# Attention's parameters loaded ahead of the page gathers, the pieces of a head group's end further apart, and four buffers each for the late keys and values

## What was changed

Three edits, in the functions shown above.

**Parameters.** The three parameter loads and the broadcast query of sample 1 move from the start of attention on SP into the mixer's `sp_out`, ahead of the two stores of states. Their tiles get fixed places in memory that is free by then (the first half of `mixT`). VectorE's block is split: the lambda tail, which needs ScalarE's exponential, goes to step 4.

**Pieces of a group's end.** Combine moves from +1 to +2, squares from +4 to +5, mean and root from +5 to +6, scale from +7 to +9, turn from +8 to +10, store from +9 to +11. The root waits in addition for the scaling of the group before.

**Late buffers.** Four buffers for late keys and four for late values. The first request is for keys 50 to 53 and values 48 to 51, then key T + 4 and value T + 4.

```diff
+        g.late.vL = [at("l_vb%d" % j, [128, 4, 512], BF16, g.buf_at + 16384 + 4096 * j) for j in range(4)]
...
             sp.wait_ge(s_hf, 1)
+            sp.dma_start(out=g.qbc1[:], in_=AP(g.qscr.tensor, 512, [[0, 128], [1, 512]])).then_inc(g.s_qb1, 16)
+            sp.dma_start(out=g.lv[:].rearrange("p a b -> p (a b)"), in_=AP(g.lamv.tensor, 0, [[0, 128], [1, 256]])).then_inc(g.s_apar, 16)
+            sp.dma_start(out=g.late.gs[:], in_=AP(g.gsub.tensor, 0, [[0, 128], [1, 128]])).then_inc(g.s_apar, 16)
+            sp.dma_start(out=g.late.m8[:], in_=g.mask8).then_inc(g.s_apar, 16)
             sp.dma_start(out=g.o_h, in_=gl[:, 2]).then_inc(s_out, 16)
...
-        self.kL = [at("l_kt%d" % j, [128, 4, 512], F32, g.low_at + 8192 * j) for j in range(3)]
-        self.vL = [at("l_vb%d" % j, [128, 4, 512], BF16, g.low_at + 24576 + 4096 * j) for j in range(2)]
+        self.kL = [at("l_kt%d" % j, [128, 4, 512], F32, g.low_at + 8192 * j) for j in range(4)]
...
-        return self.g.kt[T % 4] if T < 50 else self.kL[(T - 50) % 3]
+        return self.g.kt[T % 4] if T < 50 else self.kL[(T - 50) % 4]
...
-        return self.vL[T % 2]
+        return self.vL[T % 4]
...
-        g.pool.wait_ge(g.k_red, T - 3 if T < 53 else T - 2)
+        g.pool.wait_ge(g.k_red, T - 3)
...
-        g.pool.wait_ge(g.v_done, T - 1)
+        g.pool.wait_ge(g.v_done, T - 3)
...
-            if m - 8 in last_m:
-                USES.append(("turn", last_m.index(m - 8), 0))
+            if m - 10 in last_m:
+                USES.append(("turn", last_m.index(m - 10), 0))
...
             dve.reduce_sum(out=lam[:, 2:3], in_=lv[:, 2, :], axis=AX.X).then_inc(s_lam, 1)
+            od.up(dve.memset(coef[:], 0.0))
+            dve_own(dve.tensor_tensor(out=prs[:, :], in0=g.qsf[:, :], in1=g.ksf[:, :], op=ALU.mult))
+            dve.reduce_sum(out=sself[:, 0, :], in_=prs[:, :].rearrange("p (a d) -> p a d", d=64), axis=AX.X)._wait_ge(od.h, od.n).then_inc(s_slf, 1)
+            dve.wait_ge(s_slf, 1)
+
+        def dve_lambda():
             dve.wait_ge(s_lex, 1)
...
-            for s_ in (1, 2):
-                sp.dma_start(out=qbc[s_ % 2][:], in_=AP(g.qscr.tensor, s_ * 512, [[0, 128], [1, 512]])).then_inc(s_qb[s_ % 2], 16)
+            sp.dma_start(out=qbc[0][:], in_=AP(g.qscr.tensor, 2 * 512, [[0, 128], [1, 512]])).then_inc(s_qb[0], 16)
...
-                if m - 8 in last_m:
-                    pe_turn(last_m.index(m - 8), ob, 128)
+                if m - 10 in last_m:
+                    pe_turn(last_m.index(m - 10), ob, 128)
...
-                if m - 4 in last_m:
-                    act_squares(last_m.index(m - 4), of_[last_m.index(m - 4) % 2], 128)
-                if m - 9 in last_m:
-                    act_store(last_m.index(m - 9))
+                if m - 5 in last_m:
+                    act_squares(last_m.index(m - 5), of_[last_m.index(m - 5) % 2], 128)
+                if m - 11 in last_m:
+                    act_store(last_m.index(m - 11))
...
+            if x:
+                pool.wait_ge(s_ob, x)
             pool.tensor_tensor(out=ss[:n, 2, :], in0=ss[:n, 1, :], in1=half[:n, :], op=ALU.pow)._wait_ge(s_ms, x + 1).then_inc(s_rt, 1)
...
-                if m - 1 in last_m:
-                    dve_combine(last_m.index(m - 1))
-                if m - 5 in last_m:
-                    dve_mean(last_m.index(m - 5), 128)
-                if m - 7 in last_m:
-                    dve_scale(last_m.index(m - 7), of_[last_m.index(m - 7) % 2], ob, 128)
+                if m == 4:
+                    dve_lambda()
+                if m - 2 in last_m:
+                    dve_combine(last_m.index(m - 2))
+                if m - 6 in last_m:
+                    dve_mean(last_m.index(m - 6), 128)
+                if m - 9 in last_m:
+                    dve_scale(last_m.index(m - 9), of_[last_m.index(m - 9) % 2], ob, 128)
...
-                if m - 5 in last_m:
-                    pool_root(last_m.index(m - 5), 128)
+                if m - 6 in last_m:
+                    pool_root(last_m.index(m - 6), 128)
...
-            for T in (50, 51, 52):
+            for T in (50, 51, 52, 53):
                 late.gather_k(T)
-            for T in (48, 49):
+            for T in (48, 49, 50, 51):
                 late.gather_v(T)
...
-                    if x == x_ + 1 and T + 3 < 64:
-                        late.gather_k(T + 3)
+                    if x == x_ + 1 and T + 4 < 64:
+                        late.gather_k(T + 4)
                 for T, x_ in late.V_UP.items():
-                    if x == x_ + 1 and T + 2 < 64:
-                        late.gather_v(T + 2)
+                    if x == x_ + 1 and T + 4 < 64:
+                        late.gather_v(T + 4)
```

More of the change, by code:

```diff
@@ L1042, in __init__ @@
         assert o + 1648 <= g.col_at + 5184
+        self.vL = []
         self.psb = g.pso.bitcast(BF16)[:, :]
     def kbuf(self, T):
-        return self.g.kt[T % 4] if T < 50 else self.kL[(T - 50) % 3]
+        return self.g.kt[T % 4] if T < 50 else self.kL[(T - 50) % 4]
     def vbuf(self, T):
-        return self.vL[T % 2]
+        return self.vL[T % 4]
     def exps(self, T):
@@ L1075, in attn_stage @@
         F = lambda name, shape, dt=F32: g.sb(name, shape, dt, st_)
-        lv = F("lv", [128, 4, 64])
+        lv = g.lv
         lam = F("lam", [128, 8])
@@ L1088, in attn_stage @@
         kt_, vb_, pE = g.kt, g.vb, g.pE
-        qbc = [F("s_qbc%d" % j, [128, 512]) for j in range(2)]
+        qbc = [F("s_qbc0", [128, 512]), g.qbc1]
         prs = F("s_prs", [NSC, 512])
         vall = F("s_vall", [128, 512])
-        late = g.late = Late(g)
+        late = g.late
         gs, ss, half, m8, pick, zz, sself, coef, osm = late.gs, late.ss, late.half, late.m8, late.pick, late.zz, late.sself, late.coef, late.osm
@@ L1097, in attn_stage @@
         osb = [F("osb%d" % j, [128, 8, 129]) for j in range(2)]
-        s_par, s_lam, s_lex = (g.sem("a_" + k) for k in ("par", "lam", "lex"))
+        s_par, s_lam, s_lex = g.s_apar, g.sem("a_lam"), g.sem("a_lex")
         s_qk, s_ex, s_av, s_osb = (g.sem("a_" + k) for k in ("qk", "ex", "av", "osb"))
@@ L1103, in attn_stage @@
         s_sx, s_v = g.s_sx, g.v_done
-        s_qb = [g.sem("a_qb%d" % j) for j in range(2)]
+        s_qb = [g.sem("a_qb0"), g.s_qb1]
         s_pp = g.sem("a_pp")
@@ L1142, in dve_own @@
             return od.up(ins)
-        def sp_params():
-            sp.dma_start(out=lv[:].rearrange("p a b -> p (a b)"), in_=AP(g.lamv.tensor, 0, [[0, 128], [1, 256]])).then_inc(s_par, 16)
-            sp.dma_start(out=gs[:], in_=AP(g.gsub.tensor, 0, [[0, 128], [1, 128]])).then_inc(s_par, 16)
-            sp.dma_start(out=m8[:], in_=g.mask8).then_inc(s_par, 16)
         def dve_params():
@@ L1162, in dve_params @@
             dve_own(dve.tensor_scalar(out=zz[:, 4, :].rearrange("p (h c) -> p h c", c=2)[:, :, 1], in0=zz[:, 4, :].rearrange("p (h c) -> p h c", c=2)[:, :, 1], scalar1=lam[:, 0:1], scalar2=-1.0, op0=ALU.mult, op1=ALU.mult))
-            od.up(dve.memset(coef[:], 0.0))
-            dve_own(dve.tensor_tensor(out=prs[:, :], in0=g.qsf[:, :], in1=g.ksf[:, :], op=ALU.mult))
-            dve.reduce_sum(out=sself[:, 0, :], in_=prs[:, :].rearrange("p (a d) -> p a d", d=64), axis=AX.X)._wait_ge(od.h, od.n).then_inc(s_slf, 1)
-            dve.wait_ge(s_slf, 1)
         def act_lambda():
@@ L1402, in pool_prompt @@
                 pool_samples(m)
-                if m - 5 in last_m:
-                    pool_root(last_m.index(m - 5), 128)
+                if m - 6 in last_m:
+                    pool_root(last_m.index(m - 6), 128)
             pool_root(15, 128)
-        sp_params(), sp_samples()
+        sp_samples()
         dve_params(), dve_prompt()
@@ L2001, in build_program @@
             g.pso = g.ps("s_pso", [128, 512], F32)
+            g.s_qb1, g.s_apar = g.sem("a_qb1"), g.sem("a_par")
+            g.late = Late(g)
+            g.lv = g.nc.alloc_sbuf_tensor_at("lv", [128, 4, 64], F32, offset=g.low_at)
+            g.qbc1 = g.nc.alloc_sbuf_tensor_at("s_qbc1", [128, 512], F32, offset=g.low_at + 12320)
             ssm_stage(g)
```

## The computation

```
hn = rmsnorm(x) ; q, k, v, u = split(hn @ w_in)          # 1024 -> 2048 columns
q, k: rotary on the first quarter of each 64-wide part
o = softmax(q1 k1) v - lam * softmax(q2 k2) v            # 4 heads, two maps each, causal
lam = exp(sum(lq1*lk1)) - exp(sum(lq2*lk2)) + lambda_init
o = rmsnorm(o, subln_g) * (1 - lambda_init)              # per head
z = state-space mixer(u)                                 # complex scan, gelu, gate w_glu
x = x + concat(o, z) @ w_o
x = x + (silu(conv3(h_a)) * h_g) @ w_down,  h = rmsnorm(x) @ w_up   # 2 x 2816 columns
y = rmsnorm(x)
```

## The kernel as it stood

| | |
|---|---|
| median of the runs | 1282.7 us (three, 1276.87 to 1295.03) |
| the profiled execution | 1281.88 us, span of its slowest core 1280.3 us |
| spans of the cores in it | 1257.2 to 1280.3 us |
| busy in the span | TensorE 78%, VectorE 64%, ScalarE 45%, GpSimd 30% |
| GpSimd's DMA queue (q0) | 133.22 MB, 49.1% of 16 engines' span |
| SP's DMA queue (q1) | 63.56 MB, 15.9% |

### Its profile

The page is one execution under the profiler, slowest core; times in us unless marked ns, Lnnn a source line. Parts: engine busy times, 40 slices in busy tenths (PEclk is TensorE's granted clock), DMA queues, the critical chain, the costliest instruction groups (busy, mean ns, idle before and its releaser), DMA issues.

```text
span 1280.3 us, 19001 instructions; the slowest of 8 cores (1257.2 to 1280.3 us)
## 1 busy us (share of the span) xinstructions
PE 1002.0 (78%) x6248; PEld 516.0 (40%) x6248; DVE 823.7 (64%) x1226; ACT 575.9 (45%) x1196; POOL 378.0 (30%) x343
## 2 busy tenths in 40 slices
PE   2568879264744677776779879788999999999998
PEld 0233434132422344443435445344555555444443
DVE  2796778855744868777875868676676666522222
ACT  1345556743433577676775225233445443311111
POOL 4122333536551343343410026875111210000000
PEclk9678899568877686788799889898999999999999
DMA  8744674559359798787946795989533996322331
GB/s 160 195 150 147 196 242 166 150 89 157 104 116 207 192 221 192 169 198 188 214 122 206 199 253 141 212 189 189 93 60 70 160 169 105 85 99 101 117 111 51
DMA packets 63694, 197.99 MB, mean 155 GB/s; under 512 B 10816, under 2 KB 21696, under 8 KB 54896
## 3 DMA queue, kind: packets, MB, share of 16 engines
q0 software_dynamic: 29520, 133.22, 49.1%
q1 hardware_dynamic: 34080, 63.56, 15.9%
HBM read 233.27 MB, written 29.62 MB: 205 GB/s over the span
## 4 chain that ended last, share of the span: by engine, by line
PE 42%; DVE 20%; issue 14%; DMA 12%; POOL 5%; ACT 3%; SPq 3%; another core or an unknown queue 0%; DVEq 0%; ACTq 0%; POOLq 0%
PE opx L1878 13%; PE opx L1785 6%; PE optr L1790 5%; PE opx L1790 4%; PE fpa L1785 3%; DVE s_kt L141 3%; PE opx L1643 3%; DMA l_vb<-cache_v,s_idx 3%; DVE l_sc L142 2%; DMA kt_early<-cache_k,s_idx 2%; PE psO L1276 2%; DMA raw_cs<-c_re 2%; DMA z_v<-cache_v,s_idx 2%; DMA wup<-w_up 2%; DMA s_qbc<-qscr 1%
## 5 line engine op out<-in xcount | busy, mean ns | idle before, releaser
L1878 PE MATMUL opx<-wdb,mT 128*128 128x512 bf16 (+1 forms) x748 | 161.7, 379 | 1.7 <-DVE cbuf L1834 1.7
L1326 ACT ACTIVATE eE<-psS 128x512 bf16<-128x512 f32 (+3 forms) x320 | 149.8, 538 | 26.9 <-PE psS L1264 18.4
L1276 PE MATMUL psO<-vA,eE 128*128 128x129 bf16 x1088 | 117.9, 251 | 43.3 <-ACT eE L1326 37.2
L1785 PE MATMUL opx<-hn2T,wup 128*128 128x412 bf16 (+1 forms) x584 | 117.9, 345 | 1.3 <-DMA wup<-w_up 1.1
L1276 PEld LDWEIGHTS psO<-vA,eE 128*128 128x128 bf16 x1088 | 81.2, 112 | 85.8 <-issue 82.7
L1804 ACT ACTIVATE cbuf<-opx,f_cvb,f_cvw 128x410 f32<-128x410 f32 (+1 forms) x73 | 50.6, 693 | 140.4 <-PE opx L1785 135.0
L1878 PEld LDWEIGHTS opx<-wdb,mT 128*128 128x128 bf16 (+1 forms) x748 | 72.5, 97 | 90.8 <-issue 2.5
L1790 PE MATMUL opx<-hn2T,wup 128*128 128x410 bf16 (+1 forms) x448 | 87.3, 337 | 0.0
L1790 PE MATMUL optr<-hn2T,wup 128*128 128x410 bf16 (+1 forms) x432 | 85.0, 339 | 0.0
L116 POOL DMA_INDIRECT s_kt<-cache_k,s_idx x34 | 44.8, 1318 | 124.1 <-DVE l_sc L142 120.3
L1830 DVE SCALAR_TENSOR_TENSOR cbuf<-opx,f_cvw,cbuf 128x410 f32<-128x410 f32 (+1 forms) x73 | 46.8, 641 | 52.6 <-ACT cbuf L1804 52.3
(11 more groups left out here) (327 smaller groups left out, 1890.0 us busy)
## 6 DMA issues: line engine op xcount, KB each, us to landing
wup<-w_up POOLq DMA_DIRECT2D x38, 512.0 KB, 9.2
xt<-xp SPq DMA_DIRECT2D x16, 512.0 KB, 7.6
oxt<-xp SPq DMA_DIRECT2D x16, 512.0 KB, 7.2
xscr<-oxt SPq DMA_DIRECT2D x16, 512.0 KB, 4.3
dxt<-xscr SPq DMA_DIRECT2D x16, 512.0 KB, 3.7
o_yp<-dxt SPq DMA_DIRECT2D x16, 512.0 KB, 2.6
wdb<-w_down POOLq DMA_DIRECT2D x22, 256.0 KB, 11.8
winb<-w_in POOLq DMA_DIRECT2D x4, 1024.0 KB, 15.1
```

The costliest lines, as they stand in the source:

```text
L1276: a = pe.matmul(accO(i), lhsT=eE[(2 * m + c) % 4][:, qt * 128:(qt + 1) * 128], rhs=vA[:, kb, h, :], start=first, stop=(kb == 4 * QB + qt), ...
L1326: act.activation(out=eE[i % 4][:, qlo:512], in_=bank["qk", m, c][:, qlo:512], func=AF.Exp, scale=0.125)._wait_ge(s_qk, i + 1).then_inc(s_e ...
L1785: m = pe.matmul(pa[x % 3][:, :nb + 2], lhsT=wup[0][WBUF[sn]][:, kc, k * 128:(k + 1) * 128], rhs=hn2T[:, kc, c0:c0 + nb + 2], start=(kc == ...
L1878: m = pe.matmul(px[i % 2][:n, hf, :], lhsT=mT[:, fc, c0:c0 + n], rhs=wdb[:, fc, hf * 512:(hf + 1) * 512], start=(fc == 0), stop=(fc == NFC ...
```

## Measured

Change in run time: -3.3%.

The changed kernel takes **1244.6 us** (median of 4 runs, 1236.3 at the fastest) against 1283.4 for the kernel before, run beside it. The ratio is 0.9667, with a 95% interval of 0.9567 to 0.9766: by it 42.7 us less (30 to 56), where 45.7 were forecast and 1236 us as the time. The medians differ by 38.8; one of the four runs was in a slow state of the chip (1331 us), and the ratio leaves it out. Timed again later, the same kernel gave 0.9653 (0.9588 to 0.9718).

The account below looks back on a forecast made before the run. The prediction took the up-projection as bound by TensorE with holes and attention by a ring through several engines. Its terms, 13.7 + 14 + 18 = 45.7 us off 1281.9, gave 1236 us, range 1213 to 1259.

Parts of the forecast that it names:

- Part 1: Start of attention: parameters and query loaded ahead of the gathers end VectorE's waits; 13.7 us, between 9 and 15.
- key 20: Attention's start: its gather lands no earlier but is wanted 14.7 us sooner; cost 0 to 5 us, 1 taken.
- Part 2: Attention's group ends: pieces further apart give TensorE two more steps before its turn; 14 us, bounds 0 to 24.3.
- the ring: Attention: the stage was said to be bound by a ring through several engines, TensorE busy 212.0 of 298 us.
- Rival C: Attention: VectorE binds at once, nothing from Part 2 and half from Part 3; 1259 us, chance 0.08.
- Part 3: Up-projection: four buffers for late keys and values remove value waits, less new weight waits; 18 us, 9 to 24.
- 5.9 was put: Up-projection: TensorE's time at 1.2 GHz behind long value waits, 1.7 us at one and 5.9 in all.
- The margin of the weights: Up-projection: weights of step 24 land at 829, wanted at 833; step 32 at 855, wanted at 856; 6 us new waits.
- never idle from 756: Up-projection: the DMA queue, working without a gap from 756, could be done at 885, last value wanted at 895.
- Rival A: Weight waits replace value waits and the group chain moves along; Parts 2 and 3 give 5 and 9; 1254, chance 0.17.
- Rival B: Attention: granted clock rises from 0.79 to 0.86, TensorE's work takes 17 us less; 1219 us, chance 0.15.
- Rival D: Attention: the clock falls in its products, at 0.60 the kernel is slower, 1302 us; chance 0.05.

Follow-up runs that it names:

- p14_all: Changed kernel plus wider group-end distances, weights requested ahead of the step's product and gathers, and GpSimd's root ahead of its step's gathers; 0.9470 of before, 1223.6 us.
- p12_wider_slab: Changed kernel with group-end pieces one or two steps later again and up-projection weights requested ahead of the step's product and gathers; 0.9616 of the kernel before.
- p2_spacing: Kernel before with only the later steps for the pieces of a group's end, including the root's extra wait; ratio 0.9887.
- p4_turn_only: Kernel before with only TensorE's turn (+8 to +10) and ScalarE's store (+9 to +11) moved; ratio 0.9995.

## Review

### Why the prediction was right, and where it was not

**The time.** 1244.6 lies 8.6 us above the forecast and inside the range. Two of its three parts stand; the mechanism of the other is refuted by the runs, and that its 14 us fit the measured time is luck.

**Part 1: right in mechanism and size.** 13.7 forecast, 11.2 to 14.0 by the stage with this edit alone and 0.89% or 11.4 us by the times. VectorE's wait for the mask, 13.3 us as a mean of the cores, is gone. The 1 us put aside for key 20 didn't come: VectorE waits for no key in the attention of the changed kernel. VectorE's chain from its block through keys 16 and 17, combine and sum is what is late next, 16.1 us long against the 16.7 forecast. In the trace of before, sixteen loads of 64 KB at the end of the mixer (uTd) took 2.3 us to land, in the median; the norm's gain, also 64 KB but issued at 392.07 beside the gathers, took 11.1. The Trainium skill (DMA: Bandwidth & Descriptors, "Queues, rings and completion order") has the DMA engines take turns between queues packet by packet. Taken alone that would let the small loads pass; the trace disagrees, as the same loads at another place gave 11 to 14 us.

**Part 2: the mechanism was wrong, and the size near by luck.** The step that failed is "its turn moves from step +8 to +10, so TensorE has two more steps of work before it asks ... 3.0 off each leaves about 3.5 in all, a gain of 21". The waits did go as told (24.8 to 5.6 with the part alone and 7.7 in the changed kernel; under 8 was forecast), but that is not where the gain is: the turn alone takes off the same 20 us of waits and leaves 0.9995 of the time. The gain is that VectorE, which does its steps strictly in order, no longer stands before the scaling and the combine while keys queue up behind it: 25.1 and 17.8 us before, 10.6 and 9.9 with the part alone. Against these 22.4 us stand 8.5 more before the mean. The prediction counted the first of these, the 25 us of the earlier trace rows, as slack "that a faster TensorE uses up", hence its cut from 21 to 14, and left the combine's wait out altogether. Both waits are on the ring. By the stage the part gives 18.4 to 21.2 us, by the times of the slowest core 1.13% or 14.5 us: the forecast of 14 lies near the second, but it was reached by cutting a gain that isn't there for a reason that points the wrong way. Rival C, that VectorE binds at once, falls: it still idles 35.8 us of the changed stage, and 25.0 in p14_all.

**Part 3: right, a little too large.** 18 forecast, 16.0 in the changed kernel and 17.0 alone. As means of the cores, the value waits of 14.1 us are gone (the forecast took the slowest core's 18.2), TensorE's busy time fell by 4.7 us (326.4 to 321.7; 5.9 was put, though three times the 1.7 worked out there are 5.1), and waits for weights rose from 1.1 to 3.6, by 2.5 against 6 forecast. The margin of the weights was placed rightly and sized too kindly: those of step 24 were to land 66 us after the start of the stage (829 less 763), 4 us ahead of their use. Instead:

```profile
818.70 1.65 PE L1790 MATMUL fpa<-hn2T,wup 128*128 128x412 bf16 x8 [2.15 <-DMA wup<-w_up]
820.14 2.94 PE L1795 MATMUL opx<-hn2T,wup 128*128 128x410 bf16 x8
822.87 1.84 PE L1790 MATMUL opx<-hn2T,wup 128*128 128x412 bf16 x8
824.55 1.55 PE L1795 MATMUL opx<-hn2T,wup 128*128 128x410 bf16 x8
```

The first of these starts 72.7 us after 746, 2.15 late. The step that was off is "never idle from 756": the DMA share is 0.40 from 773 to 783, so some 6 us of the engines' time were empty there, about as much as the weights were later than counted (6.7 us). In that stretch GpSimd multiplied two keys, and the next request stood behind them:

```profile
769.37 9.05 POOL L1452 TENSOR_TENSOR l_kt<-l_kt,l_qbc 128x2048 f32<-128x2048 f32 x2
778.37 1.17 POOL L1732 DMA_DIRECT2D wup<-w_up  x2
```

p12_wider_slab, which puts the request for weights ahead of that step's product, agrees with this: their waits fall to 0.6 us.

**Rival A** told the weights' waits rightly in kind; but they are 2.5 us more, where its 9 us for part 3 needed 15, and the turn waits didn't stay as its other half had it. **Rival B came true in part.** The clock granted in attention is 0.84, and TensorE's busy time there fell from 205.6 to 193.2 us (mean of the cores) for the same products; p2_spacing alone has 197.9. The Trainium skill (TensorE: Matmul & The Clock Gate, Part 1) has sustained work raise the clock, and the trace agrees: TensorE's idle time in the stage is 82.0 us before and 59.6 after. But in p4_turn_only the products take 3.5 us less as well (a part of which is noise: the kernels with unchanged attention lie between 204.2 and 206.3), and the time is no less. B's 17 us presumed that TensorE's time is the stage's time. The likely reading is that cheaper products turn into waits while VectorE's order sets the pace; as no experiment changed the clock alone, its share in the 34.8 us of the stage is not shown. **Rival D** is refuted: both stages show a higher clock, 0.84 for 0.79 and 0.99 for 0.97.

**Why the slowest core shows less than the mean.** The stages give 34.8 us (attention) and 16.0 (up-projection), 50.8 in all, and the mean span fell by 51.5. But before, the slowest core was 9.2 us above the mean, and after it is 21.7. Core 5 enters attention at 405.1, where the mean is at 390.3, so it is 15 us late before it reaches anything that the change touches. Before, the cores entered between 380.5 and 402.4; the spread is not new, but there the last to enter (core 4) was not the slowest at the end. In the chain that ended last an early long piece on core 5 is a load of page indices:

```profile
5.87 31.36 DMA k_p<-poff
```

No experiment was made on this, and the load alone doesn't explain it: six cores have their indices at 24 to 27 us and core 5 at 37.3, but core 7 only at 39.5, and core 7 enters attention at 394.1. What makes core 5 late stays open.

### What to carry to other kernels

When several engines run in a ring, each strictly in its order, a wait at the end of a chain tells who asks, not what costs. Move the asker alone and see whether the wait turns up elsewhere: here 20 us of one wait vanished and 0.05% of the time with it. Look then for an engine of the ring whose work stays the same while its idle time falls with the stage (here VectorE, 217 us of work), list all of its waits, and move their steps together, as moving one hands the wait to the next. And in a queue shared by prefetches and by loads that are due, issue the due ones first within a step.

### What the runs showed of the hardware

In the up-projection, which TensorE bounds, a wait of TensorE costs more than itself. There 14.1 us of value waits less 2.5 new ones gave 16 to 17 us of time, some 4 to 5 more than the waits; TensorE's busy time for the same products fell by 4.7. In the timeline above, the group of products right behind the wait of 2.15 us takes 1.65 us, the next 2.94 and the one after it 1.84, and only then 1.55. The granted clock is 0.97 in the first group's stretch, 0.50 (1.2 GHz) from 820.1 to 822.9, and 1.00 again from 824.5. So here the products that a wait made slow are not those right behind it, but those one group further on; behind the long wait of the earlier trace rows the first group was the slowest, with 0.50 granted from its start.
